# Moving the interleaved dense parts from the projections to the chunk steps of a hybrid decoder layer

**Profile.** How to read it: one execution, slowest core, us unless ns; L and a number is a source line. 1 busy time by engine, 2 the same in 40 slices (tenths; PEclk the granted TensorE clock), 3 DMA queues, 4 the chain that set the end, 5 groups by cost and what they waited for, 6 DMA issues and landing times.

```text
span 1874.5 us, 33531 instructions; the slowest of 8 cores (1861.0 to 1874.5 us)
## 1 busy us (share of the span) xinstructions
PE 1499.0 (80%) x13424; PEld 731.4 (39%) x13424; DVE 849.2 (45%) x1517; ACT 737.1 (39%) x1344; POOL 68.1 (4%) x112
## 2 busy tenths in 40 slices
PE   5684778979798889797899697978997854889945
PEld 2323633433354434343444243334442312454432
DVE  1565434356544252656353526483444255443331
ACT  3553434446334343563243426542432234411221
POOL 1000000000000000000000100000001001000000
PEclk9685568979899989798999798989997876899967
DMA  9942025964458444122122442221313846113397
GB/s 201 238 126 58 2 91 107 216 161 135 136 128 202 138 148 163 68 91 90 56 105 102 157 146 102 96 70 68 114 58 110 270 157 176 68 46 135 112 307 243
DMA packets 41605, 243.52 MB, mean 130 GB/s; under 512 B 4720, under 2 KB 5104, under 8 KB 22128
## 3 DMA queue, kind: packets, MB, share of 16 engines
q1 hardware_dynamic: 21024, 138.12, 20.9%
q0 software_dynamic: 15824, 71.80, 17.6%
q10 hardware_dynamic: 4608, 31.46, 5.0%
HBM read 227.49 MB, written 48.44 MB: 147 GB/s over the span
## 4 chain that ended last, share of the span: by engine, by line
PE 61%; DVE 16%; ACT 9%; DMA 8%; issue 6%; SPq 0%; ACTq 0%; DVEq 0%; POOL 0%; POOLq 0%
PE ps L1040 13%; PE ps L1028 10%; PE ps L996 8%; PE ps L604 4%; PE ps L717 4%; DMA sb_yring<-wbf 3%; PE ps L1007 2%; DMA sb_xring<-wbfx 2%; PE ps L805 1%; PE ps L696 1%; PE ps L685 1%; PE ps L793 1%; PE ps L881 1%; DVE sb_arx L1541 1%; PE ps L781 1%
## 5 line engine op out<-in xcount | busy, mean ns | idle before, releaser
L1028 PE MATMUL ps<-sb_hT,sb_yring 128*128 128x512 bf16 (+1 forms) x1280 | 277.0, 371 | 10.6 <-DMA sb_yring<-wbf 7.3
L1040 PE MATMUL ps<-sb_yring,sb_ary 128*128 128x512 bf16 (+1 forms) x1088 | 269.3, 396 | 12.6 <-DMA sb_yring<-wbf 7.7
L1667 DVE TENSOR_TENSOR sb_ary<-sb_ary 128x512 bf16<-128x512 f32 (+1 forms) x160 | 95.2, 596 | 163.4 <-ACT sb_ary L1345 162.5
L1028 PEld LDWEIGHTS ps<-sb_hT,sb_yring 128*128 128x128 bf16 x1280 | 109.7, 106 | 141.3 <-issue 52.5
L1345 ACT ACTIVATE sb_ary<-ps 128x512 f32<-128x512 f32 (+1 forms) x160 | 83.2, 522 | 191.2 <-PE ps L1028 190.1
L996 PE MATMUL ps<-sb_hT,sb_yring 128*128 128x512 bf16 (+1 forms) x640 | 140.8, 369 | 20.8 <-DMA sb_yring<-wbf 10.2
L1040 PEld LDWEIGHTS ps<-sb_yring,sb_ary 128*128 128x128 bf16 (+1 forms) x1088 | 102.7, 101 | 136.3 <-issue 38.5
L1642 DVE SCALAR_TENSOR_TENSOR sb_ary<-sb_ary,ps 128x512 f32<-128x512 f32 (+1 forms) x80 | 47.5, 594 | 218.6 <-PE ps L996 190.4
L1674 DVE TENSOR_TENSOR sb_ary<-sb_ary,ps 128x512 f32<-128x512 f32 (+1 forms) x68 | 46.7, 687 | 151.2 <-PE ps L1040 151.1
L717 PE MATMUL ps<-sb_hT,sb_xring 128*128 128x512 bf16 (+1 forms) x448 | 92.0, 363 | 19.0 <-DVE sb_arx L1471 10.5
L604 PE MATMUL ps<-sb_hT,sb_xring 128*128 128x512 bf16 (+1 forms) x448 | 89.5, 348 | 16.6 <-DMA sh_s<-sb_arx 5.6
(11 more groups left out here) (277 smaller groups left out, 2313.3 us busy)
## 6 DMA issues: line engine op xcount, KB each, us to landing
sb_yring<-wbf SPq DMA_DIRECT2D x72, 1024.0 KB, 5.5
sb_xring<-wbfx ACTq DMA_DIRECT2D x28, 1024.0 KB, 6.1
sb_yring<-wbf SPq DMA_DIRECT2D x32, 768.0 KB, 6.0
sb_yring<-wy POOLq DMA_DIRECT2D x18, 1024.0 KB, 11.7
wbf<-sb_yring SPq DMA_DIRECT2D x18, 1024.0 KB, 5.5
sb_ary<-xp POOLq DMA_DIRECT2D x16, 512.0 KB, 7.4
y_p<-sb_ary POOLq DMA_DIRECT2D x16, 512.0 KB, 4.8
sb_yring<-wy POOLq DMA_DIRECT2D x8, 768.0 KB, 9.5
```

The source lines that it names most:

```text
L1028: m = e.matmul(p, wu[:, k, (fb % 4) * 128:(fb % 4 + 1) * 128], h[:, k, 0:n], start=k == 0, stop=k == 7)
L1040: m = e.matmul(p, Y.aT[:, k, i * 128:i * 128 + r], wd[k // 8][:, k % 8, :], start=k == 0, stop=k == 15)
L1667: e.tensor_tensor(Y.aT[:, s % 16, 0:n], rl, rl, ALU.mult)._wait_ge(*on("rl", b, s)).then_inc(*inc("aT", b, s))
```

**Old kernel.**

| measure | value |
|---|---|
| time, median of 3 runs | 1879.09 us (1878.85 to 1883.09) |
| the profiled execution's own time | 1876.18 us |
| its span, slowest core | 1874.5 us |
| spans of the eight cores | 1861.0 to 1874.5 us |
| TensorE matmul busy | 1499.0 us (80%) |
| VectorE busy | 849.2 us (45%) |
| ScalarE busy | 737.1 us (39%) |
| mean granted TensorE clock | 0.856 |
| TensorE in the chain that ended last | 61% |
| VectorE, ScalarE, DMA, issue in that chain | 16%, 9%, 8%, 6% |
| HBM traffic of a core | 147 GB/s over the span |

**Reference program.**

```python
h = rmsnorm(x)
u = h @ w_in                      # [HGRN q,f,i,g | RWKV r,k,v,lora | gates]
# HGRN2, chunks of 64:
b = cumsum(log f); o = (q*exp(b)) @ S + att @ v
S = S*exp(b_last) + (k*exp(b_last-b)).T @ v
o_a = rmsnorm_heads(o) * norm_w * silu(g)
o_b = rwkv7(u_b, ...)
x = x + (gate_a*(o_a @ w_a_out) + gate_b*(o_b @ w_b_out)) @ w_out
x = x + square(relu(rmsnorm(x) @ w_up)) @ w_down
y = rmsnorm(x)
```

**Change tried.** It changes only the rooms that the HGRN branch returns. A projection (12 of them) gives 0.65 for 1.5, a step of the values (5) 0.6 for 1.2, and each later step of the HGRN branch 1.7 for 1.0. The functions of ScalarE and VectorE get the same numbers, so that the order stays the same on all engines. For a full block the sum was 18 + 6 + 19 = 43.0 and is 7.8 + 3.0 + 32.3 = 43.1. For the sample block it was 18 + 6 + 11 = 35, of which 8 are the state steps that keep their 2.0 each, and is 7.8 + 3.0 + 13.1 = 23.9. The instructions of branch and dense parts themselves don't change.

```diff
--- before.py
+++ after.py
@@ pe_hgrn @@
             for s in range(12):
...
                 m.then_inc(*inc(("f_mm", "q_mm", "g_mm")[p], b, j))
-                yield 1.5
+                yield 0.65
             e.wait_ge(*x_in(b, 3))
...
             for j in range(5):
...
                     m.then_inc(*inc("v_mm", b, j))
-                yield 1.2
+                yield 0.6
...
                 m.then_inc(*inc("kt_tr", b, i))
                 if i % 2:
-                    yield
+                    yield 1.7
...
                         m.then_inc(*inc("su_mm", 8 * b + 2 * i + ci))
-                yield
+                yield 1.7
...
                             m.then_inc(*inc("po_half", b, i))
-                            yield
+                            yield 1.7
                     m.then_inc(*inc("po_mm", b, i))
-                    yield
+                    yield 1.7
...
             m.then_inc(*inc("ms_mm", b))
-            yield
+            yield 1.7
...
                 e.matmul(pst[2 + i % 2][:, 0:4 * r], spread8(i), B.rs8[0:8, 0:4 * r], start=True, stop=True).then_inc(*inc("rb_mm", b, i))
-                yield
+                yield 1.7
```

**Estimate beforehand.** It took the first branch's projections as bound by TensorE alone. Minus 4.5 and plus 4.9 us gave about +0.4 for each of three periods, DMA +2, sample period 0: 1879 + 1 + 2, given as about 1881 us, range 1862 to 1896.

**Effect.** The kernel now needs 2.4% more time.

The kernel became slower: 1927.14 us by the median of 4 runs, 1879.99 us before on the same chips, ratio 1.0241 with a 95% interval of 1.0218 to 1.0264, some 45 us.

The account below looks back on a forecast made before the run.

Parts of the forecast that it names:

- the sample block: Sample period: room shrinks by about 11 (6.5 parts), which go to the end; idle time bound by state transfers; 0 us, give or take 5.
- The full periods: Three periods whose full HGRN branch keeps room 43: net about +0.4 us each, with +2 us for DMA in the first.
- Projections bound by TensorE, their parts paid again: First branch's projections: TensorE busy all 21.00 us; dense parts taken out give back their own time, paid again in chunk steps.
- Hidden waits in the chunk steps, -4.5 us: Chunk steps: denser work hides waits for mask (4.5 us) and state copy (2.7 us), 2.7 of 7.2 us kept: minus 4.5.
- A longer wait for the keys, +4.9 us: Values step: 1.7 us less covers the key wait; two more table loads with the Tanh cost 3.2 us; sum 4.9.
- DMA in the first such period, +2 us: First full period: DMA is full (1.02 of its share) and weight pieces are wanted sooner: +2 us.
- The clock, zero: Around the chunk steps: denser steps may keep the clock up, the longer wait ahead may pull it down; counted as zero.
- The other side: Denser chunk steps keep the clock full through norm and output steps, some 6 us per period: 1863 us; chance of faster 0.32.

**Why the prediction was wrong.**

**Where it failed: the sample block.** The prediction noted that the sample block's room shrinks by about 11, that 6.5 dense parts go behind the branch, and put this at "0 us, give or take 5", on the ground that idle time there is bound by state transfers. Measured: the period of the sample block went from 343.4 to 379.8 us, and that is the main cause of the 45 us. With the new rooms in the sample block alone the kernel took 1.0178 of before; with them in the prompt blocks alone 1.0054, the sample period at 342.7 us. With the whole change and only the lost room given back, to the sample block's state steps, the ratio was 1.0048 and that period 343.7 us. So it is the fallen sum of rooms (35 to 23.9 in the HGRN steps), not the thinner projections.

The 36 us are: HGRN steps -2.4, shared projections +7.7, RWKV tile and state steps +18.1, post steps and dense rest +12.1, the remainder ahead of the branch. Two things were overlooked. First, if idle time in the sample block's HGRN steps is bound by state transfers, parts taken out of them give back little, while at the end, where TensorE is busy throughout, they cost their full time: the steps gave back 2.4 us, and the post steps and the rest took 12.1 us more. Given back to the state steps, the parts cost 3.2 us. Second, the prediction had no term for the later steps of the branch, whose rooms are unchanged. They keep the number of their parts, but the list stands 6.55 parts earlier. The whole parts change which kind a step meets (in the RWKV steps 15 up and 5 down parts in place of 8 and 12), and the half part changes the places. In the RWKV steps 816 matmuls took 90.19 us of TensorE for 81.44 (818) before, at a clock of 0.80 for 0.88, and idle time grew from 18.5 to 27.3 us.

Of their 18.1 us, 13.0 lie in the loop over the heads' states, 48.0 us for 35.0. There three of four dense parts now stand right behind the first head of a pair, where the next head waits for VectorE, and one did before. At the full clock a part there costs 2.4 us (down) or 3.0 us (up) over the 2.6 us of an empty place, while behind the second head a part of 3.46 us added 1.7 us, and up and down parts came out alike (7.4 us to the next head). An estimate from these intervals: 3 times 3.0 less 2.4 is 6.6 us more behind first heads, and two parts fewer behind second heads give back up to 1.7 us each, so the placing is 3 to 7 us of the 13.0, and the rest stands beside the lower clock, 0.72 for 0.85 over the loop (the 61 matmuls of L939 took 5.63 us for 3.31). With the lost room given back just ahead of the RWKV steps, these took 99.9 us, as before (99.7), and the rest 66.7, as before; that the shifted pairing is the cause of the 18.1 us is thus shown. How they divide between place, kind of part and clock was only read from the traces; no run moved one without the others. In the shared projections TensorE's idle time grew from 20.2 to 27.2 us on core 7; no run took those 7.7 us apart.

That more parts stood behind the branch is the lesser share: with the room cut at the branch's post steps instead, so that as many parts came last and nothing earlier moved, the ratio was 1.0023, about 4 us.

**The full periods: a small loss as forecast, but not from its terms.** Predicted +3 us for the three, two of them for DMA (the sum 1879 + 1 + 2 is 1882, not 1881); measured 1143.3 to 1154.3 us, +11 us, and 1.0054 for the kernel with this half alone. The terms, on core 7 in the second such period unless said otherwise:
- Projections bound by TensorE, their parts paid again: right; TensorE was busy for 21.00 of 21.00 us before and after.
- Hidden waits in the chunk steps, -4.5 us: the waits for mask and state copy fell from 7.2 to 0.7 us. But 3.4 us came back as a wait of the first output part for the merge of the last gate part, and 1.6 us as one of the norm step for the squares, both unforeseen.
- A longer wait for the keys, +4.9 us: it grew from 3.1 to 7.4 us, by 4.3, and the trace has the two table loads of 1.28 us around the one Tanh. Four loads came in each period, not two.
- DMA in the first such period, +2 us: no such loss came. DMA was at 0.97 of its share and TensorE had no idle time in the window looked at. By the medians of eight cores the projections of the first period had taken 50.6 us and those of the second 49.0; after the change both took 33.5, and the whole first period 386.3 us for 386.0.
- The clock, zero: it was kept in the norm steps (0.94 in the window where 0.61 stood), lost ahead of the chunk steps (0.73 and 0.76), and low again in the output steps, 0.55 for 0.54. In the third period these had 0.52 for 0.78.

The largest piece was in no term: the output steps grew from 9.6, 8.1 and 7.2 us in the three periods to 10.7, 10.7 and 11.2, together 7.7 of the 11 us. One transpose part more stands in them, and in the third period the clock was lower; no run took the two apart. All steps ahead of them, from the projections on, together took 98.6, 98.4 and 99.5 us for 99.1, 96.9 and 98.1, a loss of 2.4 us over three periods, where the prediction had some 1 us.

**The other side**, the clock kept full through norm and output steps, with 1863 us: the clock was kept in the norm steps alone, at 0.94 for 0.61, and no time was won by it in sum; ahead of the chunk steps, behind the longer wait, and in the third period's output steps it was lower than before. The range of 1862 to 1896 us would have held the prompt half alone (1887.56 us); it was set by those periods, and the one sample period had no more than 5 us in it.

**What to carry to other kernels.**

Where filler is dealt out by credit along a branch, check the sum of the credit for every kind of block that the code serves, not only for the common one: a sum that falls shifts every later pairing of branch step and filler, and a shift that is no whole number of parts also moves the places. And price a filler part by the place it falls into: beside an update that the branch waits for anyway, and with a long group of matmuls behind it, a part of 3.46 us cost 1.7 us here; between two short branch steps, with its own last instruction in VectorE's order ahead of the branch's, a part of 1.90 us cost 2.4 to 3.0 us. Filler belongs where the branch waits for transfers; 6.5 parts cost 3 us there, and 11 us as one bunch.

**What the runs showed of the hardware that was not expected.**

- The clock of the RWKV steps was 0.80 for 0.88, and that of their state loop 0.72 for 0.85, in a loop in which no wait of TensorE was longer than 2.70 us; 61 matmuls of 64x64 took 5.63 us there for 3.31. In such a stretch the weight loads of an up part with 512 columns began at 1724.94, 1725.37, 1725.80 and 1726.22 us, 0.43 us apart; at the full clock the twelve matmuls of a gate part took 2.59 us from first start to the next part's. These are the two levels of 1.2 and 2.4 GHz; the Trainium skill, page "TensorE: Matmul & The Clock Gate", section "Wait — 56ns, not 53.3ns?", has 426.7 and 215.7 ns from start to start for 512 columns, and the trace agrees with both.
- Steps that met the same dense parts in the same places repeated themselves closely over kernels: the RWKV steps took 99.7, 100.1 and 99.9 us, the post steps and rest 66.7 us in all three, with the steps ahead of them up to 18 us apart in time.
